# Shifted copies of a layer's first channel chunk issued by SyncE alone, with the weight loads two blocks ahead held behind them

## What was changed

For chunk 0 of each pass, the copies of row groups 2 and 3 (8 of the 16) were issued by ScalarE and counted on a semaphore of their own, `rina`; SyncE issued the 8 of row groups 0 and 1. Now SyncE issues all 16, counted on `rin[0]`, and `rina` is gone with its waits. ScalarE no longer waits for chunk 0's product nor issues copies before it takes the sigmoid of chunk 1. GpSimd now waits, ahead of loading the block za of q = 2 (and so ahead of all that follows in its program), until chunk 0's 16 copies have landed.

```diff
@@ SIGS / DMA semaphores
-        ... "pin", "rin0", "rin1", "rina", "xin0", ...
+        ... "pin", "rin0", "rin1", "xin0", ...
@@ pe_program, conv(c)
                     pe.wait_ge(K.rin[c % 2], (g, l, c))
-                    if c == 0:
-                        pe.wait_ge(S["rina"], (g, l))
@@ act_program
-            act.wait_ge(S["fha"], (g, l, 0))
-            if G.has_s:
-                act.wait_ge(S["fsa"], (g, l, 0))
-            act.wait_ge(S["glu"], (g, l, 0, G.end))
-            shifted(nc.scalar, S["rina"], (g, l), K, G, 0, (2, 3))
             for t in second_tiles(G, l):
                 gate("zg", "a", "sga", "glu", (g, l, 1, t.idx), t.n)
@@ dve_program, past_a(G, l, c)
             dve.wait_ge(K.rin[c % 2], (G.idx, l, c - 2))
-            if c == 2:
-                dve.wait_ge(S["rina"], (G.idx, l))
@@ pool_program
         gate_before(i)
+        if (kind, q) == ("za", 2):
+            pool.wait_ge(K.rin[0], (g, l, 0))
@@ sp_program
-                shifted(nc.sync, K.rin[c % 2], (g, l, c), K, G, c, (0, 1) if c == 0 else (0, 1, 2, 3))
+                shifted(nc.sync, K.rin[c % 2], (g, l, c), K, G, c, (0, 1, 2, 3))
```

More of the change, by code:

```diff
@@ L207, in __init__ @@
         dma = lambda n: Sig(es.enter_context(nc.semaphore(n)), n, was.get(n), 16)
-        for n in [f"wload{i}" for i in range(NSLOT)] + [f"xpart{t}{k}" for t in range(2) for k in range(4)] + ["pin", "rin0", "rin1", "rina", "xin0", "xin1", "xin2", "yout0", "yout1", "yout2", "yold0", "yold1", "xnew0", "xnew1", "cin0", "cin1", "fin0", "fin1", "pout0", "pout1", "xain", "stin", "sfin", "mout", "fout", "scopy"]:
+        for n in [f"wload{i}" for i in range(NSLOT)] + [f"xpart{t}{k}" for t in range(2) for k in range(4)] + ["pin", "rin0", "rin1", "xin0", "xin1", "xin2", "yout0", "yout1", "yout2", "yold0", "yold1", "xnew0", "xnew1", "cin0", "cin1", "fin0", "fin1", "pout0", "pout1", "xain", "stin", "sfin", "mout", "fout", "scopy"]:
             self.s[n] = dma(n)
```

## The computation

```python
def layer(x, ...):
    h = rmsnorm(x, norm1_g)
    z = h @ w_in                                   # (D=1024) -> 5D
    za, zg, zp, gate_a, gate_b = columns of z      # each D wide
    a = za * jax.nn.sigmoid(zg)
    a, new_conv = causal_dwconv(a, prev_conv, conv_dw)       # width 31, per channel
    a = jax.nn.silu(layernorm(a + conv_b, ln_g, ln_b)) @ w_conv_out
    p = multiscale_pool(zp, prev_pool) ; p = p @ w_pool (4 groups) * pool_scale
    x = x + (sigmoid(gate_a) * a + sigmoid(gate_b) * p) @ w_out
    up, new_ffn = causal_dwconv(rmsnorm(x, norm2_g) @ w_up, prev_ffn, ffn_dw)   # width 3
    v, g = halves of up
    x = x + (gelu(g) * v) @ w_down
    return x, ...
```

## Where the time went without the edit

| what | value |
|---|---|
| time, median of 3 | 2165.88 us (2165.58 to 2297.36) |
| profiled execution, its own time | 2165.33 us |
| span of the profiled core, of all cores | 2164.3 us, 2156.1 to 2164.3 us |
| PE busy | 2081.5 us, 96% of the span |
| DVE, ACT, POOL busy | 58%, 42%, 18% |
| granted TensorE clock of that core | 0.989 |
| DMA issues of shift by SyncE | 240 of 105.1 KB (median 2.3 us to landing), 240 of 65.6 KB (3.1 us) |
| DMA issues of shift by ScalarE | 16 of 105.1 KB (10.4 us), 16 of 65.6 KB (8.1 us) |
| DMA issues of w_in blocks by GpSimd | 80 of 512.0 KB (7.5 us) |
| DMA share of the core's engines, 50 to 70 us, 1580 to 1615 us | 0.82, 0.89 |

### Its profile

How to read it: one execution, slowest core, us unless ns; L and a number is a source line. 1 busy time by engine, 2 the same in 40 slices (tenths; PEclk the granted TensorE clock), 3 DMA queues, 4 the chain that set the end, 5 groups by cost and what they waited for, 6 DMA issues and landing times.

```text
span 2164.3 us, 39811 instructions; the slowest of 8 cores (2156.1 to 2164.3 us)
## 1 busy us (share of the span) xinstructions
PE 2081.5 (96%) x13440; PEld 1018.2 (47%) x13440; DVE 1265.9 (58%) x2360; ACT 899.9 (42%) x1775; POOL 392.7 (18%) x529
## 2 busy tenths in 40 slices
PE   5999999999999999998998999999989999999996
PEld 2444444444444444434554555555545545455553
DVE  3547487723637487724655558784156474688813
ACT  3236255512235255432337335553133472455512
POOL 1000034410000034400000003442000000144410
PEclk9999999999999999999999999999999999999998
DMA  7853544445654534456886333333377534243344
GB/s 146 188 103 71 81 75 79 76 71 112 159 104 72 91 72 79 77 128 123 200 188 146 78 51 68 69 70 75 57 159 163 124 65 79 40 72 66 57 84 91
DMA packets 81318, 211.44 MB, mean 98 GB/s; under 512 B 16256, under 2 KB 31360, under 8 KB 80768
## 3 DMA queue, kind: packets, MB, share of 16 engines
q0 software_dynamic: 38880, 133.71, 35.8%
q1 hardware_dynamic: 36352, 64.03, 11.4%
q10 hardware_dynamic: 5888, 11.16, 1.8%
HBM read 284.79 MB, written 16.78 MB: 139 GB/s over the span
## 4 chain that ended last, share of the span: by engine, by line
PE 90%; DMA 2%; ACT 2%; DVE 2%; issue 2%; ACTq 1%; DVEq 0%; POOL 0%; SPq 0%; POOLq 0%
PE bank L438 34%; PE bank L618 31%; PE bank L665 15%; PE bank L509 6%; PE bank L469 2%; PE bank L427 2%; ACTq L694 1%; DMA shift<-aext 1%; PE bank L520 1%; DMA spool<-state_pool 1%; PE bank L523 1%; DMA wslot<-w_in 0%; ACT sq L710 0%; DVE h L974 0%; ACT sg L741 0%
## 5 line engine op out<-in xcount | busy, mean ns | idle before, releaser
L618 PE MATMUL bank<-h,wslot 128*128 128x512 bf16 x2816 | 617.8, 379 | 5.1 <-DVE x L1256 4.6
L438 PE MATMUL bank<-h,wslot 128*128 128x510 bf16 (+1 forms) x2992 | 591.9, 351 | 11.2 <-DVE aext L1051 8.7
L618 PEld LDWEIGHTS bank<-h,wslot 128*128 128x128 bf16 x2816 | 271.8, 98 | 329.3 <-issue 8.6
L438 PEld LDWEIGHTS bank<-h,wslot 128*128 128x128 bf16 x2992 | 272.6, 98 | 303.8 <-issue 28.3
L1280 DVE SCALAR_TENSOR_TENSOR accg<-bank,fw,accg 128x510 f32<-128x510 f32 (+1 forms) x440 | 293.8, 668 | 102.1 <-ACT accg L926 102.0
L665 PE MATMUL bank<-act,wslot 128*128 128x510 bf16 (+1 forms) x1760 | 336.8, 348 | 0.0
L1365 POOL TENSOR_TENSOR act<-acc,gl 128x510 bf16<-128x510 f32 (+1 forms) x220 | 246.5, 1121 | 400.2 <-ACT gl L908 352.8
L1280 DVE SCALAR_TENSOR_TENSOR acc<-bank,fw,acc 128x510 f32<-128x510 f32 (+1 forms) x440 | 292.7, 665 | 11.7 <-ACT acc L926 11.4
L741 ACT ACTIVATE sg<-bank 128x510 f32<-128x510 f32 (+1 forms) x240 | 126.6, 533 | 322.4 <-PE bank L438 211.5
L710 ACT ACTIVATE sq<-x 128x510 bf16<-128x510 f32 (+1 forms) x184 | 100.1, 560 | 365.3 <-DVE x L1302 259.4
L665 PEld LDWEIGHTS bank<-act,wslot 128*128 128x128 bf16 x1760 | 160.7, 98 | 159.7
(11 more groups left out here) (96 smaller groups left out, 1566.9 us busy)
## 6 DMA issues: line engine op xcount, KB each, us to landing
wslot<-w_up POOLq DMA_DIRECT2D x88, 512.0 KB, 6.5
wslot<-w_in POOLq DMA_DIRECT2D x80, 512.0 KB, 7.5
shift<-aext SPq DMA_DIRECT2D x240, 105.1 KB, 2.3
wslot<-w_down POOLq DMA_DIRECT2D x32, 512.0 KB, 6.8
shift<-aext SPq DMA_DIRECT2D x240, 65.6 KB, 3.1
wslot<-w_conv_out POOLq DMA_DIRECT2D x16, 512.0 KB, 8.1
wslot<-w_out POOLq DMA_DIRECT2D x16, 512.0 KB, 7.1
wslot<-w_down POOLq DMA_DIRECT2D x16, 384.0 KB, 9.1
```

Of the source, the lines that this page charges most:

```text
L438: ins = nc.tensor.matmul(K.bank[b][:, 0:t.n], lhsT=w[:, kc, 128 * cc:128 * (cc + 1)], rhs=src[:, kc, t.lo:t.lo + t.n], start=(kc == 0), st ...
L618: return nc.tensor.matmul(K.bank[b][:, 0:2 + t.n if one else 10 * NWIN], lhsT=w[:, kc, 128 * cc:128 * (cc + 1)], rhs=rhs, start=(kc == 0), ...
```

## Timing with the edit

The kernel needs nearly the same time, 0.48% more.

The changed kernel takes 2177.18 us (median of 6) where the kernel before takes 2165.73 us: a ratio of 1.0048, interval [1.0034, 1.0062]. It is slower by some 10 us.

The account below looks back on a forecast made before the run. TensorE, busy 96% of the span, was taken as the bound, so only idle gaps near each pass's first convolution could be won. Gains of 1.5, 4.5, 7 and 4.5 us sum to 17.5, taken as 15.5: 2150.5 us, between 2142 and 2162.

Parts of the forecast that it names:

- In the first two passes the first convolution's wait for the copies goes: First convolution of passes one and two: its waits for shifted copies, 7.6 us in two, can be won.
- 7 us in the third pass: Third pass: the 4.68 us wait goes, and 96 matmuls behind it take 16.0 instead of 18.84 us.
- 4.5 us in the fourth pass: Fourth pass: the 3.75 us wait and some 2.9 us of slow matmuls go; 4.5 us net.
- The bank that waits for chunk 2's product: Fourth pass: the convolution's bank comes free only after chunk 2's product, which waits for copies landing near 1608.5.
- The held loads cost nothing: Weight loads behind the hold: start 8 to 13 us later, first used some 20 us after that, so no cost.
- The forecast gains of 1.5 and 4.5 us in the first two passes: First pass gains about 1.5 us; second 4.5 us: about 3 from earlier copies, up to 1.7 of slow clock.
- The prediction's way to a slower time: Three loads bunch, delay chunk 1's copies or reach chunk 4 late, 3 us per pass; one-queue copies no sooner; 2172 us.

## Review

### Why the prediction was wrong

The main cause: the change makes GpSimd hold three weight loads of 512 KB until chunk 0's copies have landed. In the first two passes (those of the first group) that moves them into the stretch in which SyncE issues the shifted copies of chunks 1 and 2 and, between these, two plain copies of old state from HBM to HBM, 1.9 MB together, which nothing waits for before the end of the program. In the kernel before, on core 7, the three loads were issued at 47.3 to 52.5 us and had landed by 61.8 us, ahead of the old state at 65.9 us. Now all this traffic is under way at once. Chunk 2's copies took 18.2 to 21.3 us from issue to landing on that core, where they had taken 2.0 to 6.8 us. TensorE waits for them ahead of the third convolution, 7.5 us in the first pass and 6.5 us in the second (medians over the cores), and for chunk 1's copies ahead of the second convolution, 2.5 and 2.6 us. Behind each of these waits part of the convolution's 64 matmuls runs at the lower clock (1.2 and not 2.4 GHz): on core 7 they take 5.3 and 5.8 us in the first pass where 3.62 is usual.

One edit shows it. The changed kernel with the old state issued later in the pass, behind chunk 7's copies, took 0.9951 [0.9932, 0.9969] of the time before, where the changed kernel took 1.0048. In it chunk 2's copies on core 7 landed 2.9 to 7.0 us after issue, and the third convolution waited on no core. The same edit on the kernel before gave 0.9990 [0.9979, 1.0000], and on the changed kernel without the hold it made no difference (1.0012 with it, 1.0009 without). So it takes both, the held loads and the old state.

How it looks in the windows of core 7 (stretch, its us; busy time of PE, PEld, DVE, ACT and POOL with instructions; granted clock, DMA share, GB/s). The kernel before, first pass:

```profile
50.00:63.00 13.00, 9.31 (x54) 4.06 (x55) 5.14 (x13) 2.77 (x5) 0.53 (x1) 1.00 1.06 245
63.00:78.00 15.00, 15.00 (x108) 6.79 (x101) 8.11 (x17) 3.68 (x6) 0.53 (x1) 0.89 0.74 221
78.00:93.00 15.00, 15.00 (x118) 6.50 (x116) 10.55 (x21) 4.37 (x8) 1.05 (x2) 1.00 0.91 168
```

The changed kernel:

```profile
50.00:63.00 13.00, 12.47 (x65) 5.51 (x67) 5.69 (x14) 3.35 (x6) 0.00 (x0) 1.00 0.35 88
63.00:78.00 15.00, 14.18 (x114) 6.34 (x106) 6.06 (x11) 4.28 (x7) 2.65 (x5) 1.00 0.85 162
78.00:92.00 14.00, 11.37 (x93) 5.11 (x94) 10.09 (x20) 2.97 (x5) 0.53 (x1) 0.88 1.02 183
92.00:105.00 13.00, 6.28 (x39) 2.64 (x40) 1.40 (x5) 1.19 (x2) 0.00 (x0) 0.85 1.03 249
```

The changed kernel with the old state issued behind chunk 7's copies:

```profile
63.00:78.00 15.00, 14.40 (x118) 6.59 (x114) 6.07 (x14) 4.28 (x7) 1.06 (x2) 1.00 1.02 212
78.00:92.00 14.00, 14.00 (x114) 6.20 (x106) 12.22 (x26) 3.64 (x7) 0.53 (x1) 1.00 0.93 202
```

Before, the DMA engines were full while chunk 0's copies went out (1.06) and had room after it (0.74). The hold empties the first stretch (0.35) and moves its work to a later one: from 78 us on they are full for 27 us, and PE is busy for 6.28 of the last 13. A share near 1 is no harm by itself: with the old state moved it is 1.02 and 0.93, and PE is busy for 28.4 of these 29 us. The harm comes where the work queued up is so much that the copies of the next chunk land 20 us after issue. The sizes and times of issues between 40 and 125 us say the same (KB each, median us from issue to landing), for the changed kernel:

```profile
wslot<-w_in POOLq DMA_DIRECT2D x7, 512.0 KB, 11.4
ncs_old<-old_conv SPq DMA_DIRECT2D x1, 1408.0 KB, 16.4
nps_old<-old_pool SPq DMA_DIRECT2D x1, 448.0 KB, 19.1
```

and for the kernel before:

```profile
wslot<-w_in POOLq DMA_DIRECT2D x8, 512.0 KB, 7.2
ncs_old<-old_conv SPq DMA_DIRECT2D x1, 1408.0 KB, 7.8
nps_old<-old_pool SPq DMA_DIRECT2D x1, 448.0 KB, 9.2
```

Point by point:

- **In the first two passes the first convolution's wait for the copies goes: right.** All 16 copies by SyncE with the loads held land in time. On core 7 the waits fell from 3.69 to 0.53 us in the first pass and from 1.82 to 0.43 us in the second.
- **7 us in the third pass: right.** ScalarE is free for chunk 1's sigmoid, the 4.7 us gap and the slow matmuls behind it are gone, and the stretch from the layer norm of the second pass to that of the third went from 510.0 to 503.9 us (this and the stretches below are medians over the cores).
- **4.5 us in the fourth pass: mis-sized.** The stretch from the layer norm of the third pass to that of the fourth went from 572.4 to 572.0 us. The bank that waits for chunk 2's product cost 1.80 us, as the prediction had it, but chunk 1's copies were late as well: SyncE began them at 1619.97, behind the 16 of chunk 0, and the loads were released at 1620.91. VectorE waited 6.78 us for them until 1638.73, and TensorE lost 1.15, 0.75 and 1.68 us for that at and behind the second convolution. The prediction followed the copies of chunk 0 and not what they push back. With the hold alone, ScalarE still issuing half of chunk 0's copies, this stretch was 570.0 us. With the copies by SyncE alone and no hold it is longest, 575.5 us, with a wait of 7.1 us at the first convolution: there the hold helps.
- **The held loads cost nothing: the step that failed.** The prediction asked only whether the held blocks arrive before TensorE uses them. They do; no wait for a weight block appears behind the hold on any core. It did not ask what the transfers meet at their new time. The forecast gains of 1.5 and 4.5 us in the first two passes became losses of 7.7 us (from TensorE's wait for h near 42 us to the layer norm of the first pass) and 8.4 us (from there to the layer norm of the second). That is 22 of the 27 us between the forecast of 2150.5 us and the 2177.2 us measured; most of the rest is the fourth pass. The prediction's way to a slower time was that the loads bunch behind the hold and delay chunk 1's copies, 3 us in each of four passes. That happened in the first two passes: the second convolution waits 2.5 and 2.6 us. But it is the smaller part. The larger, the wait of some 7 us for chunk 2's copies at the third convolution, comes with the old state, which the prediction does not name. That its 2172 us lies near the 2177 us measured is in part luck.
- **Neither half of the change costs much alone.** With the 16 copies by SyncE and no hold the kernel took 1.0009 [0.9977, 1.0041] of the time before; with the hold and ScalarE still issuing half of them, 1.0006 [0.9996, 1.0016]. In that second run the third convolution of the first pass already waits 5.78 us on core 7, but the gain at the first one pays for it, and the second waits on no core. With SyncE alone chunk 1's copies and the old state are issued later (old state at 73.1 us, 21.8 us after the first copy, against 18.3 us there), and the second convolution is hit too. So the two waits have different makings. That of the third takes the held loads and the old state: it stands with either way of issuing the copies, and goes when the old state is moved (tried with the copies by SyncE alone). That of the second takes the held loads and the copies by SyncE alone: it is gone when either is undone, and stays with 2.0 and 1.5 us (medians in the first and second pass) when the old state is moved. A run with the hold, half of the copies by ScalarE and the old state moved wasn't made.
- **Queue or engines.** The copies of chunk 2 are issued right behind the old state on SyncE's queue, and it was natural to blame the order in the queue. With the old state issued by ScalarE, some 3 us sooner, the kernel took 1.0106 [1.0087, 1.0126] of the time before, and TensorE waited 19.27 us ahead of the second convolution on core 2. Chunk 1's last copies took 21.9 us to land and chunk 2's 16.2 to 21.3 us, with the old state in another queue. Another queue does not shield the copies. This agrees with what the Trainium skill says in "DMA: Bandwidth & Descriptors", section "Issuing engines are not separate DMA queues": transfers run on the same 16 DMA engines and interleave, whichever engine began them. What the order in SyncE's own queue adds in the changed kernel is not shown.

Left open: how much of the delay is the bytes and how much the size of the packets. The old state goes in 32 packets of 45,056 bytes and 16 of 28,672 in each first-group pass, the shifted copies of that group in packets of 2,100 bytes. In the first pass a packet of 45,056 bytes took 2.2 to 2.7 us in the kernel before and 2.6 to 3.8 us in the changed one (means of each core; core 7 has the largest step, from 2.3 to 3.8 us). A run with the old state cut into small packets would tell; it wasn't tried.

### What to carry to other kernels

A load that is held back does not vanish; before holding it, list every transfer that goes out in the stretch into which it moves, those without any reader too, and ask whose landing they delay. Transfers that nobody waits for (here a plain copy of old state) belong where no copy that an engine waits for goes out with them or right behind them (here behind chunk 7's copies, the last of the pass), and they should be moved there first: the same change then gains 0.5% where it lost 0.5%. Giving such a transfer to another engine's queue was no way out here.

### What the runs showed of the hardware

The size of the effect was not expected. The view of the tile shift on core 7, 48 to 125 us, gives its copies' time from issue to landing, for the kernel before and then for the changed one:

```profile
DMA to landing us min/median/max: 2.0/5.2/9.6
```

```profile
DMA to landing us min/median/max: 1.9/8.0/21.3
```

The longest in the kernel before are chunk 0's copies, 5.9 to 9.6 us, beside early weight loads. The longest in the changed kernel are chunk 2's, 18.2 to 21.3 us for a copy of 65.6 KB. They were issued at 74.5 to 84.4 us, with the two HBM-to-HBM copies of 1.9 MB together (issued at 73.1 us) and the weight loads issued at 75.6, 77.3 and 90.0 us; the three held loads had landed only some 79 us into the span. With the same held loads and the old state moved, chunk 2's copies took 2.9 to 7.0 us on this core. In the kernel before, moving the old state changed the time by 0.1%.
